# Order of the moving columns in the large products of a two-block transformer kernel

**Profile.** How to read it: one execution, slowest core, us unless ns; L and a number is a source line. 1 busy time by engine, 2 the same in 40 slices (tenths; PEclk the granted TensorE clock), 3 DMA queues, 4 the chain that set the end, 5 groups by cost and what they waited for, 6 DMA issues and landing times.

```text
span 2631.2 us, 42140 instructions
## 1 busy us (share of the span) xinstructions
PE 2577.9 (98%) x16543; PEld 2358.0 (90%) x16543; DVE 1771.7 (67%) x2180; ACT 1388.4 (53%) x1931; POOL 254.4 (10%) x387
## 2 busy tenths in 40 slices
PE   7999999999999999999999999999999999999998
PEld 6889999899988998888889888988988888999887
DVE  6859865665666886667667766666666666687665
ACT  3654447543544665445445654554554454575643
POOL 4231012100100121001001100100110010022000
PEclk8999999999999999999999999999999999999999
DMA  9649954475555445555554365565465555554553
GB/s 367 210 150 368 357 165 135 136 256 179 203 198 194 154 145 181 197 192 185 192 191 153 113 228 191 183 204 195 169 205 194 197 185 191 176 169 136 185 191 128
DMA packets 349407, 509.63 MB, mean 194 GB/s; under 512 B 9413, under 2 KB 302364, under 8 KB 345180
## 3 DMA queue, kind: packets, MB, share of 16 engines
q1 hardware_dynamic: 344080, 494.89, 54.9%
q0 software_dynamic: 4384, 12.00, 1.3%
q10 hardware_dynamic: 812, 0.91, 0.1%
HBM read 505.93 MB, written 1.84 MB: 193 GB/s over the span
## 4 chain that ended last, share of the span: by engine, by line
PE 86%; DVE 5%; ACT 4%; issue 2%; DMA 1%; POOL 0%; DVEq 0%; ACTq 0%; SPq 0%
PE B L641 20%; PE B L642 10%; PE Y L604 9%; PE Y L606 9%; PE Y L605 9%; PE B L604 8%; PE B L605 8%; PE B L606 8%; ACT w_hi L1456 1%; DVE w_lo L2020 1%; DVE M L2030 1%; DMA M<-in_w_ada 1%; ACT junk L1467 1%; PE B L979 1%; PE B L1101 0%
## 5 line engine op out<-in xcount | busy, mean ns | idle before, releaser
L2020 DVE TENSOR_TENSOR w_lo<-raw,w_hi 128x2048 fp32r<-128x2048 f32 (+1 forms) x412 | 936.4, 2273 | 220.1 <-ACT w_hi L1456 219.9
L1456 ACT ACTIVATE w_hi<-raw 128x2048 fp32r<-128x2048 f32 (+1 forms) x425 | 803.8, 1895 | 432.5 <-PE B L642 259.8
L641 PE MATMUL B<-h_both,w_hi 128*128 128x512 f32 x2304 | 809.9, 394 | 0.0
L642 PE MATMUL B<-h_both,w_lo 128*128 128x256 f32 x2304 | 646.3, 281 | 0.0
L641 PEld LDWEIGHTS B<-h_both,w_hi 128*128 128x128 f32 x2304 | 432.6, 188 | 97.9
L642 PEld LDWEIGHTS B<-h_both,w_lo 128*128 128x128 f32 x2304 | 434.5, 189 | 1.7
L604 PE MATMUL B<-h_both,w_hi 128*128 128x256 f32 x1356 | 385.6, 284 | 1.0 <-DVE w_lo L2020 0.7
L605 PE MATMUL B<-h_both,w_hi 128*128 128x256 f32 x1356 | 382.4, 282 | 0.0
L606 PE MATMUL B<-h_both,w_lo 128*128 128x256 f32 x1356 | 382.2, 282 | 0.0
L2030 DVE TENSOR_TENSOR xn<-B,xn 128x256 f32<-128x256 f32 (+1 forms) x296 | 114.3, 427 | 345.9 <-ACT xn L1461 337.7
L604 PE MATMUL Y<-w_hi,a_hi 128*128 128x512 f32 x812 | 308.1, 379 | 0.0
(11 more groups left out here) (376 smaller groups left out, 3510.8 us busy)
## 6 DMA issues: line engine op xcount, KB each, us to landing
raw<-in_ffn_w_in SPq DMA_DIRECT2D x176, 1024.0 KB, 5.0
raw<-in_ffn_w_out SPq DMA_DIRECT2D x88, 1024.0 KB, 4.8
raw<-in_w_gate_up SPq DMA_DIRECT2D x44, 1024.0 KB, 5.7
M<-in_w_ada SPq DMA_DIRECT2D x37, 1024.0 KB, 8.7
raw<-in_hgrn_w_in SPq DMA_DIRECT2D x32, 1024.0 KB, 5.3
raw<-in_w_down SPq DMA_DIRECT2D x22, 1024.0 KB, 4.9
raw<-in_w_in SPq DMA_DIRECT2D x14, 1024.0 KB, 5.5
raw<-in_diff_w_in SPq DMA_DIRECT2D x12, 1024.0 KB, 5.1
```

What stands on the lines that cost most here:

```text
L641: pe.matmul(B[banks[c]], hi[:, s], h_both[:, k, :, :].rearrange("p a b -> p (a b)"), start=k == 0, stop=False)
L642: mm = pe.matmul(B[banks[c]][:, 0:S], lo[:, s], h_hi[:, k, :], start=False, stop=k == KD - 1)
L1456: act.activation(w_hi[st.n % RING][:, 0:n], raw[st.r % RING][:, 0:n], ACT.Copy).then_inc(unit_rounded, 1)
L2020: dve.tensor_tensor(w_lo[s][:, 0:n], raw[st.r % RING][:, 0:n], w_hi[s][:, 0:n].bitcast(F32), ALU.subtract).then_inc(unit_split, st.step("" ...
```

**Timings so far.**

| what | value |
|---|---|
| profiled execution, its own time | 2633.02 us |
| its span in the trace | 2631.2 us |
| granted TensorE clock, mean | 0.995 |
| PE busy | 2577.9 us, 98% |
| DVE busy | 1771.7 us, 67% |
| ACT busy | 1388.4 us, 53% |
| DMA, mean | 194 GB/s |
| chain that ended last: PE | 86% of the span |
| chain, L641 and L642 (the wide pairs) | 20% and 10% |
| chain, L604, L605, L606 into B | 8% each |
| chain, L604, L605, L606 into Y | 9% each |
| L641 and L642, wide pairs | 2304 each |
| L604 with h_both moving and 256 columns, into B | 1356 |
| L604 with weights moving and 256 columns (+1 forms), into B | 680 |

**Reference program.**

```python
def swiglu_2(x, w_in, w_out):
    g, u = jnp.split(x @ w_in, 2, axis=-1)
    return (jax.nn.silu(g) * u) @ w_out
...
    for i in range(DEPTH_2):
        kind, j = i % N_MIXERS, i // N_MIXERS
        gn = norm_gains[i]
        h = h + 0.5 * rmsnorm_2(swiglu_2(rmsnorm_2(h, gn[0]), ffn1_w_in[i], ffn1_w_out[i]), gn[1])
        hn = rmsnorm_2(h, gn[2])
...
        h = h + rmsnorm_2(m, gn[3])
        h = h + 0.5 * rmsnorm_2(swiglu_2(rmsnorm_2(h, gn[4]), ffn2_w_in[i], ffn2_w_out[i]), gn[5])
```

**Modification.** The moving operand of the large products is read alternately from its two halves, and the results are written in order, so a bank's neighbouring columns belong to the two halves. For products that move weights the view `alternating` is taken; for those that move activations `h_both` is laid out by tile of 128 tokens, and tokens are read alternately from the two tiles. Whatever reads those banks steps by two (`shuffled`) and writes halves, and the split parts of the SwiGLU products are laid out by tile. Some copies out of a bank become two or four. The products `v_f`, `uq` and `ukv` of the first block still read in order.

```diff
-        h_both = sb("h_both", [P, KD, 2, S], F32R)
-        h_hi, h_lo = (h_both[:, :, i, :] for i in range(2))
+        h_both = sb("h_both", [P, KD, NT, 2, P], F32R)
+        h_hi, h_lo = (h_both[:, :, :, i, :] for i in range(2))
...
+        def by_tile(v):
+            return v.rearrange("p k (t j) -> p k t j", t=NT)
+
+        def tile_first(v):
+            return v.rearrange("p (t k j) -> p k t j", t=NT, k=2)
+
+        a_both = [by_tile(v[:, :, :]) for v in (a_hi, a_lo)]
+        act_parts = [tile_first(v[:, 0:2, :].rearrange("p a b -> p (a b)")) for v in (a_hi, a_lo)]
+        last_rows = [h_both[:, i].rearrange("p t a j -> p (t a j)") for i in range(2)]
+        last_parts = [tile_first(v) for v in last_rows]
+
+        def alternating(v):
+            return v.rearrange("p (two n) -> p n two", two=2)
+
+        def shuffled(v):
+            return v.rearrange("p (n two) -> p two n", two=2)
+
+        def halves(v):
+            return v.rearrange("p (two n) -> p two n", two=2)
...
+            def tokens_of(v):
+                return v.rearrange("p t j -> p j t")
...
-                        mm = mm3(o[:, c * S:c * S + S], hi[:, s], lo[:, s], h_hi[:, k, :], h_lo[:, k, :],
+                        mm = mm3(o[:, c * S:c * S + S], hi[:, s], lo[:, s], tokens_of(h_hi[:, k]), tokens_of(h_lo[:, k]),
                                  k == 0, k == kt - 1)
...
-                        pe.matmul(B[banks[c]], hi[:, s], h_both[:, k, :, :].rearrange("p a b -> p (a b)"), start=k == 0, stop=False)
-                        mm = pe.matmul(B[banks[c]][:, 0:S], lo[:, s], h_hi[:, k, :], start=False, stop=k == KD - 1)
+                        pe.matmul(B[banks[c]], hi[:, s], h_both[:, k].rearrange("p t a j -> p (a j) t"), start=k == 0, stop=False)
+                        mm = pe.matmul(B[banks[c]][:, 0:S], lo[:, s], tokens_of(h_hi[:, k]), start=False, stop=k == KD - 1)
...
-            def moving(os, name, n, lh, ll, kt, stride, halfway=None):
+            def moving(os, name, n, lh, ll, kt, stride, halfway=None, by=lambda v: v):
...
-                            mm = mm3(o, lh[:, k, t * P:t * P + P], ll[:, k, t * P:t * P + P], hi[:, s], lo[:, s],
+                            mm = mm3(o, lh[:, k, t, :], ll[:, k, t, :], by(hi[:, s]), by(lo[:, s]),
                                      k == 0, k == kt - 1)
...
-                        s, rows_of = slice(k * n, k * n + n), slice(t * P, t * P + P)
+                        s = slice(k * n, k * n + n)
+                        rounded, rest = alternating(hi[:, s]), alternating(lo[:, s])
...
-                            mm = mm3(out, h_hi[:, k, rows_of], h_lo[:, k, rows_of], hi[:, s], lo[:, s], k == 0, k == KD - 1)
+                            mm = mm3(out, h_hi[:, k, t, :], h_lo[:, k, t, :], rounded, rest, k == 0, k == KD - 1)
...
-                    mm = act.activation(out[:, t, :], bank[:, t * CH:t * CH + CH], ACT.Identity, scale=stat[:, 2, t:t + 1])
+                    mm = act.activation(halves(out[:, t, :]), shuffled(bank[:, t * CH:t * CH + CH]), ACT.Identity, scale=stat[:, 2, t:t + 1])
...
-                        i = act.activation(h_hi[:, k, t * P:t * P + P], turned_bank(p, t, k), ACT.Identity,
+                        i = act.activation(h_hi[:, k, t, :], turned_bank(p, t, k), ACT.Identity,
...
-                    tt(tmp[:, 2 * S:4 * S], tmp[:, 0:2 * S], gate_scaled if wide(p, tag) else B[1], ALU.mult)\
+                    tt(halves(tmp[:, 2 * S:4 * S]), shuffled(tmp[:, 0:2 * S]), shuffled(gate_scaled if wide(p, tag) else B[1]), ALU.mult)\
```

More of the change, by code:

```diff
@@ L246, in program, with shuffled_pair, halves_pair @@
         B = [b[:, :] for b in B]
+        def by_tile(v):
[12 more added lines that the diff above has]
+            return v.rearrange("p (two n) -> p two n", two=2)
+        def shuffled_pair(v):
+            return v.rearrange("p (h n two) -> p h two n", h=2, two=2)
+        def halves_pair(v):
+            return v.rearrange("p h (two n) -> p h two n", two=2)
         def sem(name):
@@ L334, in program @@
         dstat = m([4, 32])
-        o_hi = [a_hi[:, 0:2, :]] + [h_hi[:, 2 * u:2 * u + 2, :] for u in range(1, 4)]
-        o_lo = [a_lo[:, 0:2, :]] + [h_lo[:, 2 * u:2 * u + 2, :] for u in range(1, 4)]
+        o_hi = [a_both[0][:, 0:2]] + [h_hi[:, 2 * u:2 * u + 2] for u in range(1, 4)]
+        o_lo = [a_both[1][:, 0:2]] + [h_lo[:, 2 * u:2 * u + 2] for u in range(1, 4)]
         lamrow = m([4, HD])
@@ L349, in pooled_parts @@
             if g == POOL_ORDER[0]:
-                return a_hi[:, 0:2, :], a_lo[:, 0:2, :]
-            return h_hi[:, 2 * g:2 * g + 2, :], h_lo[:, 2 * g:2 * g + 2, :]
+                return a_both[0][:, 0:2], a_both[1][:, 0:2]
+            return h_hi[:, 2 * g:2 * g + 2], h_lo[:, 2 * g:2 * g + 2]
         rows_c, ident_c = tmp[:, 0:P], tmp[:, P:P + 8]
@@ L596, in _ @@
             pe.sem_inc(unit_multiplied, RING)
-            def alternating(v):
-                return v.rearrange("p (two n) -> p n two", two=2)
+            def tokens_of(v):
+                return v.rearrange("p t j -> p j t")
             def mm3(o, lh, ll, rh, rl, first, last):
@@ L795, in work @@
                             pe.wait_ge(vector_step, st.at(f"{ready}.h{t}.{k // part_of(ready)}"))
-                        s, rows_of = slice(k * n, k * n + n), slice(t * P, t * P + P)
+                        s = slice(k * n, k * n + n)
+                        rounded, rest = alternating(hi[:, s]), alternating(lo[:, s])
                         if part == "rounded":
-                            pe.matmul(out, h_hi[:, k, rows_of], hi[:, s], start=k == 0, stop=False)
-                            mm = pe.matmul(out, h_lo[:, k, rows_of], hi[:, s], start=False, stop=False)
+                            pe.matmul(out, h_hi[:, k, t, :], rounded, start=k == 0, stop=False)
+                            mm = pe.matmul(out, h_lo[:, k, t, :], rounded, start=False, stop=False)
                         elif part == "rest":
-                            mm = pe.matmul(out, h_hi[:, k, rows_of], lo[:, s], start=False, stop=k == KD - 1)
+                            mm = pe.matmul(out, h_hi[:, k, t, :], rest, start=False, stop=k == KD - 1)
                         else:
-                            mm = mm3(out, h_hi[:, k, rows_of], h_lo[:, k, rows_of], hi[:, s], lo[:, s], k == 0, k == KD - 1)
+                            mm = mm3(out, h_hi[:, k, t, :], h_lo[:, k, t, :], rounded, rest, k == 0, k == KD - 1)
                     return mm
@@ L818, in moving_half @@
                     s = slice(k * CH, k * CH + CH)
-                    mm = mm3(o[:, t * CH:t * CH + CH], h_hi[:, k, t * P:t * P + P], h_lo[:, k, t * P:t * P + P],
-                             hi[:, s], lo[:, s], k == 0, k == KD - 1)
+                    mm = mm3(o[:, t * CH:t * CH + CH], h_hi[:, k, t, :], h_lo[:, k, t, :],
+                             alternating(hi[:, s]), alternating(lo[:, s]), k == 0, k == KD - 1)
                 if name:
@@ L844, in down @@
                     pe.wait_ge(vector_step, st.at(f"{p}.{prev}.act", back))
-                    into_y(f"{p}.{tag}.down", a_hi, a_lo, first, False)
+                    into_y(f"{p}.{tag}.down", *act_parts, first, False)
                 def last_inputs(t, i):
@@ L885, in ffn @@
                 body("last", names[-1])
-                into_y_pair(p, (f"{p}.last.down", f"{p}.end.down"), ((a_hi, a_lo), (h_hi, h_lo)), False, True,
+                into_y_pair(p, (f"{p}.last.down", f"{p}.end.down"), (act_parts, last_parts), False, True,
                             last_inputs)
@@ L920, in mixer1 @@
                 moving([[(B[1], 512), (B[2][:, 0:256], 256)], [(B[3], 512), (B[2][:, 256:512], 256)]],
-                       f"{p}.uq", 768, a_hi, a_lo, 2, 768)
+                       f"{p}.uq", 768, *a_both, 2, 768)
                 pe.wait_ge(gpsimd_step, st.at(f"{p}.logf"))
@@ L928, in mixer1 @@
                 at("ukv0")
-                moving([[(B[0], 512)], [(B[4], 512)]], f"{p}.ukv0", 512, a_hi[:, 2:3, :], a_lo[:, 2:3, :], 1, 512)
+                moving([[(B[0], 512)], [(B[4], 512)]], f"{p}.ukv0", 512, a_both[0][:, 2:3], a_both[1][:, 2:3], 1, 512)
                 pe.wait_ge(vector_step, st.at(f"{p}.uq.ev1"))
@@ L934, in mixer1 @@
                 at("ukv1")
-                moving([[(B[5], 512)], [(B[1], 512)]], f"{p}.ukv1", 512, a_hi[:, 2:3, :], a_lo[:, 2:3, :], 1, 512)
+                moving([[(B[5], 512)], [(B[1], 512)]], f"{p}.ukv1", 512, a_both[0][:, 2:3], a_both[1][:, 2:3], 1, 512)
                 def scores(j):
@@ L1087, in mixer1 @@
                 at("out3")
-                into_y_pair(p, (f"{p}.out3", f"{p}.out1"), [(h_hi[:, 2 * u:2 * u + 2, :], h_lo[:, 2 * u:2 * u + 2, :]) for u in (3, 1)],
+                into_y_pair(p, (f"{p}.out3", f"{p}.out1"), [(h_hi[:, 2 * u:2 * u + 2], h_lo[:, 2 * u:2 * u + 2]) for u in (3, 1)],
                             False, True, ready, MIX_LOADS[l].index("out1") - MIX_LOADS[l].index("out3") - 1)
@@ L1113, in moving_unit @@
```

(63 more changed lines are left out.)

42 lines of the change are left out of this document (21 added, 21 removed).

**Forecast.** TensorE, busy 98% of the span, was taken to bound the kernel. Pairs (48 us) and narrow products (some 50 us) were to save about 98 us, less some 5 us for readers and waits: 2540 us, range 2515 to 2590.

**Outcome.** Change in run time: -3.0%.

The kernel takes 2554.35 us (median of 4 runs, 2553.9 to 2554.49) against 2633.36 us in the same session, a ratio of 0.9699 (95% interval 0.9682 to 0.9716): 79 us less. The forecast was 2540 us within 2515 to 2590.

What follows compares the result with a forecast made beforehand.

Steps and rivals of the forecast that it cites:

- The pairs of 512 and 256 columns: Folded gate and up products: from 0.347 us to 0.324 to 0.327 us a pair, 48 us over 2304 pairs.
- The narrow products: Roughly 6,500 products of 256 columns: from 0.119 to about 0.109 us each, 62 us, of which some 50 us counted.
- way to a slower kernel: Weight loads hold narrow products, pairs gain little, stepped reads lengthen steps PE waits for: about 2650 us; chance of slower 0.03.
- The forecast's 12 us between 62 and 50: Narrow products: 62 us saved, some 50 counted, as their lines carry 631 of 774 us on the chain.
- the boundaries between layers stay as they are: Boundaries between layers were expected to stay unchanged; no time was given for them.
- The readers: Bank readers stepping by two, split copies and waits ending later on DVE: only some 5 us added, DVE busy 67%.
- the price of a stepped reader: DVE products already reading Y with a step take 685 ns for 512 columns, the same as unstepped ones.

**Why the prediction was right in its direction and range, and wrong in the size of one term.**

The main cause: TensorE streams moving columns faster when they are read alternately from two halves than when they are read in order, and PE sets the time. With the new layout and the new readers kept but all of these products reading in order, the kernel took 2636.3 us against 2634.3 us before and 2554.4 us with the change, so the order of reading carries the whole gain, some 82 us, and the layout and the readers give back about 2, which is not clear of the noise.

**The pairs of 512 and 256 columns** were forecast to come to 0.324 to 0.327 us and to bring 48 us. They came to 0.327 us, from 0.347, and with them alone put back in order the kernel took 2604.9 us, so they bring 50.6 us. This step held, at the slow end of its paces: 0.327 us less the 0.216 us of 512 alternating columns leaves 0.111 us for the pair's 256, as much as a narrow product takes.

**The narrow products**, those of 256 columns outside the pairs, were forecast to come from 0.119 to about 0.109 us, the alternating pace of 512 columns carried over by the column. That was to take 62 us off TensorE's work, of which 50 were counted, because these products' lines had only 631 of their 774 us on the chain that ended last. They came to 0.112 us. Between all products of the change in order (2636.3 us) and only the pairs in order (2604.9 us), PE's busy time fell by 40.7 us and the kernel's time by 31.4 us. The step that failed is the pace: the forecast let a narrow product's time fall with its columns and had no floor under it. With 192 in place of 256 moving columns the pace stayed at 0.112 us and the kernel at 2554.5 us; with 96 of 128 weight columns besides, it fell to 0.085 us and the kernel to 2504.7 us. So a narrow product is held by its 128 weight columns as soon as its moving columns come faster. The prediction had the weight loads only in its way to a slower kernel, where the narrow products gain nothing; here they cut the gain. At 0.112 us the some 6,500 products save an estimated 45 us in place of 62; why 40.7 were measured is open.

Not all of the 40.7 us reached the time: PE gives 8.5 us back as idle time. With the narrow products reading alternately it waits longer for ScalarE's squares in the differential attention (3.6 to 5.5 us), for VectorE in the HGRN mixer (2.4 to 3.6 us) and for weights being split (1.1 to 2.3 us), and it waits 3.3 us for VectorE's update of `x` ahead of a stage, a wait that does not show with everything in order. The forecast's 12 us between 62 and 50 allowed for such time, and 31.4 of 40.7 us is about the same share as 50 of 62, so this part was about right in size. Its sentence that the boundaries between layers stay as they are did not hold for their waits: the one for `x` lies there. The pairs gave back 1.2 us.

The Trainium skill, in "TensorE: Matmul & The Clock Gate", section "LDWEIGHTS (loading the stationary operand)", puts a weight load at its columns divided by 1.2 in ns; by that, as an estimate, 107 ns for 128 columns and 80 ns for 96. The distances from start to start in the traces, 112 and 85 ns, lie within some 5 ns of these; a load's own record lasts longer, 0.19 and 0.17 us, and the next load starts before it ends. The 85 ns alone do not test the page: its 192 moving columns, at the 0.42 ns per column of the alternating products, would take an estimated 81 ns by themselves.

**The readers** were forecast to cost some 5 us together with new waits. The stepped readers and the layout alone cost about 2 us (2636.3 against 2634.3 us), although the multiplication grew from 692 to 896 ns; with that multiplication unstepped the kernel took 2552.0 us, within the uncertainty of the changed kernel's 2554.4. The forecast took the price of a stepped reader from instructions that read Y, which is PSUM, and those still show 685 ns; where both operands lie in SBUF the step costs 204 ns. It lies beside the path, with DVE busy 70%. The larger cost is the idle time of PE, 12.4 us in all. Of this 2.7 us were there with the readers and the layout alone (53.3 to 56.0 us); the rest came with the faster products.

Together: 48 us forecast and 50.6 measured for the pairs, 50 and 31.4 for the narrow products, 5 and about 2 for the readers, which is 93 forecast and 80 measured in parts, 79 as a whole. The outcome lies in the range because the pairs came as forecast and the range had room for the 19 us that the narrow products fell short.

**What to carry to other kernels.**

Where TensorE is busy throughout and streams 4-byte moving columns, compare the distance from start to start of products that read in order with that of any that read from two far halves: here 0.45 against 0.42 ns per column, 3% of the whole kernel. Before scaling such a saving to narrower products, look for a floor that the weights set: with 128 weight columns, products of 256 alternating columns took 0.112 us, and so did products of 192. Here the banks took the results in order and the readers shuffled, at about 2 us. The two halves lay 512 or 1024 bytes apart; a step of two, 8 bytes, made the same products twice as slow as reading in order, so test a distance before relying on it.

**What the runs showed of the hardware that was not expected.**

Read with a step of two, a pair took 0.695 us against 0.347 in order and 0.327 from two halves 1 KB apart; the narrow products 0.229, 0.119 and 0.112 us, with halves 1 KB apart where activations move and 512 bytes apart where weights move. The Trainium skill, in "SBUF — State Buffer", section "Door 1: The DMA port swizzle", says that SBUF is read in lines of 16 bytes, that two hits on a line suffice for full pace and that each read that crosses to a new line pays. By that a step of two words would be free and two far halves would pay on every column; on TensorE's moving operand the measured order is the other way round, and the measurement decides.

A quarter less of the columns in most narrow products changed nothing at all, 2554.48 against 2554.35 us, at the same pace.

A DVE multiplication of 512 columns whose two operands were both read from SBUF with a step of two took 896 ns against 692; with one of them in PSUM (the chunks whose up product is read from its bank) 853 against 686 ns. The scaling of Y, whose only stepped operand lies in PSUM, took 685 ns with the step, as an unstepped subtraction of 512 columns did before.
